# Norming and turning span 1 during span 0's picking, with 21 fetched rows moved to other stages

## The edit

Span 1's `x` is loaded during span 0's queries, behind the query tile 6. ScalarE squares it behind query tile 12 and takes the roots behind tile 26; VectorE makes the mean squares after side 7 of the picking and scales `x_in` after side 13. TensorE turns it right behind span 0's last query tile and score, in half banks ordered by channel tile, into banks 6, 7, 0 to 3, and 6, 7 again, so that bank 4 and 5 of the scores stay out of it; ScalarE evicts with the gain as its scale, and copies the last score only behind that. Span 0 has four places for scores, two of them in `by_token`, which span 1 alone uses. The stages "norm", "lora" and "turn" take no fetched rows any more (14), and span 0's own picking 35 in place of 42; "head" takes 2 more, "conv" 10, "w_out" 8, and the rest, 1, goes to the first dense segment.

```diff
--- before.py
+++ after.py
@@ -66,10 +66,9 @@
 
 N_ROWS = BLOCKS * 2 * PICKS
 U = N_ROWS // 2
-ROWS = {"norm": 6, "lora": 4, "turn": 4, "low": 8, "head": 28, "conv": 20, "scan": 68,
-        "gate": 4, "w_out": 14, "norm2": 8, "side": 40}
+ROWS = {"low": 8, "head": 30, "conv": 30, "scan": 68, "gate": 4, "w_out": 22, "norm2": 8, "side": 40}
 POINTS = 4
-OWN = [max(0, 3 * (i - POINTS) // 2 + 2) for i in range(HEADS * POINTS)]
+OWN = [max(0, 5 * (i - POINTS) // 4 + 2) for i in range(HEADS * POINTS)]
 assert OWN[-1] + sum(ROWS.values()) <= U
 
 
@@ -355,6 +354,8 @@
         q_T = [S[:, q0 + i * SPAN:q0 + (i + 1) * SPAN] for i in range(4)]
         sc = [S[:, q0 + 4 * SPAN + i * SPAN:q0 + 4 * SPAN + (i + 1) * SPAN].rearrange("p (b n) -> p b n", b=BLOCKS)
               for i in range(2)]
+
+        SCORES = [4, 2]
         t0 = q0 + 6 * SPAN
 
         def take(n):
@@ -379,7 +380,9 @@
         g_e = take(BLOCKS * PICKS)
         g_s, g_r = take(BLOCKS * HEADS), take(BLOCKS * HEADS)
 
-        by_token = take(3 * BLOCKS * PICKS).rearrange("p (a b k) -> p a b k", a=3, b=BLOCKS)
+        by_token = take(3 * BLOCKS * PICKS)
+        sc += [by_token[:, i * SPAN:(i + 1) * SPAN].rearrange("p (b n) -> p b n", b=BLOCKS) for i in range(2)]
+        by_token = by_token.rearrange("p (a b k) -> p a b k", a=3, b=BLOCKS)
         assert t0 <= S_COLS
 
 
@@ -468,6 +471,8 @@
         x_hi_made, x_lo_made = sem("x_hi_made"), sem("x_lo_made")
 
         NB8 = BLOCKS * 4
+        TURN_BANKS = (6, 7, 0, 1, 2, 3, 6, 7)
+        TURNED_OUT = [NB8, NB8 + KT]
         TK_SIDE = 5 * BLOCKS
         TK_HEAD = [6 * BLOCKS + len(EXPERTS), 6 * BLOCKS + len(EXPERTS) - 1]
         TK_SPAN = [SIDES * TK_SIDE + HEADS * n for n in TK_HEAD]
@@ -545,14 +550,17 @@
                     sp.wait_ge(fin_dve, FIN.after(n, "out"))
                     sp.dma_start(A["out"][n * P:(n + 1) * P, :], fin_block(span, b)).then_inc(stored, 16)
 
+            def load_x(span):
+
+                xs = A["x"][span * SPAN:(span + 1) * SPAN, :].rearrange("(b p) d -> b p d", p=P)
+                for b in range(BLOCKS):
+                    sp.dma_start(x_in[:, b, :], xs[b]).then_inc(x_loaded[b], 16)
+
             for span in range(SPANS):
                 rows = slice(span * SPAN, (span + 1) * SPAN)
-                if span:
-                    sp.wait_ge(acc_set, span * BLOCKS)
                 xs = A["x"][rows, :].rearrange("(b p) d -> b p d", p=P)
-                for b in range(BLOCKS):
-                    sp.dma_start(x_in[:, b, :], xs[b]).then_inc(x_loaded[b], 16)
                 if span == 0:
+                    load_x(0)
                     sp.dma_start(con[:, :], A["consts"]).then_inc(consts_in, 16)
                     sp.dma_start(vec[:, :], A["vecs"]).then_inc(consts_in, 16)
                     sp.dma_start(w2a2[:, :], A["w2a2"]).then_inc(consts_in, 16)
@@ -587,6 +595,9 @@
                         if span:
                             sp.wait_ge(turned2, 2 * NB8)
                         sp.dma_start(keys, A["keys"]).then_inc(keys_loaded, 16)
+                    if span == 0 and i == 6:
+                        sp.wait_ge(acc_set, BLOCKS)
+                        load_x(1)
 
             v_rows = A["peer_v"].rearrange("(e1 e2) d -> e2 e1 d", e2=NKEYS)
             for i, (kind, g, j) in enumerate(TILES):
@@ -651,6 +662,20 @@
                         mm = pe.transpose(banks[n][:, j * P:(j + 1) * P], src[:, b, k * P:(k + 1) * P], ident)
                     mm.then_inc(done, 1)
 
+            def turn_next():
+
+                pe.wait_ge(norm_dve, NORM1.after(2 * BLOCKS - 1, "scaled"))
+                for n in range(NB8):
+                    if n == 2:
+                        pe.wait_ge(*tile_taken(0, W_TILES + Q_TILES - 1))
+                    if n >= 6:
+                        pe.wait_ge(turned_out, NB8 + 2 * (n - 5))
+                    for k in (2 * n, 2 * n + 1):
+                        for b in range(BLOCKS):
+                            mm = pe.transpose(banks[TURN_BANKS[n]][:, k % 2 * SPAN + b * P:k % 2 * SPAN + (b + 1) * P],
+                                              x_in[:, b, k * P:(k + 1) * P], ident)
+                    mm.then_inc(turned, 1)
+
             def pair_mm(bank, lhsT, rhs, terms=1):
 
                 for h in range(PAIRS):
@@ -677,19 +702,19 @@
 
             for span in range(SPANS):
 
-                if span:
-                    pe.wait_ge(*tile_taken(span - 1, W_TILES + Q_TILES - 1))
-                    pe.wait_ge(score_out, span * SIDES)
-                turn(x_in, norm_dve, lambda b: NORM1.after(span * BLOCKS + b, "scaled"), turned)
-
-
-                pe.wait_ge(turned_out, NB8 * (span + 1))
+                if span == 0:
+                    turn(x_in, norm_dve, lambda b: NORM1.after(b, "scaled"), turned)
+                else:
+                    turn_next()
+                pe.wait_ge(turned_out, TURNED_OUT[span])
                 pe.wait_ge(pad_set, span + 1)
                 for j in range(3):
                     tile(span, j, j, lambda k: hT_v[:, k, :], WID)
 
 
                 pe.wait_ge(lora_split, 4 * (span + 1))
+                if span:
+                    pe.wait_ge(score_out, span * SIDES)
                 for n, (c0, c1) in enumerate(((0, P), (P, 2 * P), (2 * P, LORA))):
                     out = banks[4 + n][0:c1 - c0, 0:SPAN]
                     for k in range(KT):
@@ -996,11 +1021,23 @@
 
                 for b in range(BLOCKS):
                     act.wait_ge(x_loaded[b], 16 * (span + 1))
-                    if span:
-                        act.wait_ge(turned2_out, NB8 * span)
-
                     act.activation(yT[:, 8 * b:8 * b + 8, :], x_in[:, b, :].rearrange("p (k t) -> p k t", k=8),
                                    ACT.Square, accum_out=ssq[:, b:b + 1]).then_inc(norm_act, 1)
+
+            def roots(span):
+
+                for b in range(BLOCKS):
+                    act.wait_ge(norm_dve, NORM1.after(span * BLOCKS + b, "mean_sq") if span == 0 else 2 * len(NORM1) + b + 1)
+                    act.activation(rstd[:, b:b + 1], ssq[:, 2 + b:3 + b], ACT.Sqrt).then_inc(norm_act, 1)
+
+            def turn_next_out():
+
+                act.wait_ge(pad_saved, 1)
+                act.activation(hT_v[:, :, 0:PAD], h_pad[:, :, :], ACT.Copy).then_inc(pad_set, 1)
+                for k in range(KT):
+                    act.wait_ge(turned, NB8 + k // 2 + 1)
+                    act.activation(hT_v[:, k, PAD:PAD + SPAN], banks[TURN_BANKS[k // 2]][:, k % 2 * SPAN:(k % 2 + 1) * SPAN],
+                                   ACT.Copy, scale=v("norm_mix", k)).then_inc(turned_out, 1)
 
             def move_residual():
 
@@ -1012,11 +1049,8 @@
 
                 if span == 0:
                     squares(span)
-                for b in range(BLOCKS):
-                    act.wait_ge(norm_dve, NORM1.after(span * BLOCKS + b, "mean_sq"))
-                    act.activation(rstd[:, b:b + 1], ssq[:, 2 + b:3 + b], ACT.Sqrt).then_inc(norm_act, 1)
-
                 if span == 0:
+                    roots(0)
                     act.wait_ge(consts_in, 48)
                 else:
                     act.wait_ge(lora_mm, 3 * span + 1)
@@ -1108,8 +1142,6 @@
                         src = src.rearrange("p (h t) -> p h t", h=PAIRS)
                     else:
                         dst = {"B_t": B_t[q], "K_t": K_t[q], "V_t": V_t[q], "W": W_b[q], "rhs": rhs_b, "SA": SA_b}[name]
-                    if span and i < 4:
-                        act.wait_ge(pad_saved, span + 1)
                     act.activation(dst, src, ACT.Copy).then_inc(scan_act, 1)
                 if span == 0:
                     out_split_hi(2)
@@ -1136,9 +1168,9 @@
                 def score_copy(s):
                     n = span * SIDES + s
                     act.wait_ge(score_mm, n + 1)
-                    if s >= 2:
-                        act.wait_ge(pick, side_after(span, s - 2))
-                    act.activation(sc[s % 2], banks[4 + s % 2][:, 0:SPAN].rearrange("p (b n) -> p b n", b=BLOCKS),
+                    if s >= SCORES[span]:
+                        act.wait_ge(pick, side_after(span, s - SCORES[span]))
+                    act.activation(sc[s % SCORES[span]], banks[4 + s % 2][:, 0:SPAN].rearrange("p (b n) -> p b n", b=BLOCKS),
                                    ACT.Copy).then_inc(score_out, 1)
 
                 for i in range(Q_TILES):
@@ -1148,10 +1180,15 @@
                     act.activation(q_T[i % 4], banks[i % 4][:, 0:SPAN], ACT.Copy).then_inc(tile_out, 1)
                     if i % 2 == 0 and i:
                         score_copy(i // 2 - 1)
+                    if span == 0 and i == 12:
+                        squares(1)
+                    if span == 0 and i == 26:
+                        roots(1)
+                if span == 0:
+                    turn_next_out()
                 score_copy(SIDES - 1)
 
                 if span == 0:
-                    squares(1)
```

(68 more changed lines are left out.)

## The computation

```python
h    = rms_norm(x, norm_mix)
proj = h @ w_in                          # 2048 x 6144: r | k | v | B | C | xc
xw, xa, xg = (h + (token_shift(h) - h) * mu_lora[i] for i in range(3))
w_log = -softplus(-(w0 + tanh(xw @ w1) @ w2)) - 0.5
a     = sigmoid(a0 + (xa @ a1) @ a2)
g     = sigmoid(xg @ g1) @ g2            # w1, a1, g1: the low-rank weights, 288 columns
y_rwkv = group_norm(rwkv7_scan(r, decay, k, v, kk, a)) ... * g
y_conv = b_gate * causal_depthwise_conv(c_gate * xc, conv_w)
x  = x + concat(y_rwkv, y_conv) @ w_out
h2 = rms_norm(x, norm_ffn)
# 8 heads, two sides of 128 keys each
q  = h2 @ wq
s  = einsum(q, keys); top_s, top_i = top_k(s, 16)        # for each side
cand_s, cand_i = top_k(first side + second side, 16)     # of 256 candidates for each head
expert, gates  = e1 * 128 + e2, softmax(cand_s)          # 128 experts per token
x  = x + sum over k of gates[k] * gelu(h2 . u_tab[expert[k]]) * v_tab[expert[k]]
out = rms_norm(x, norm_final)
```

## The kernel as it stood

| | |
|---|---|
| time, median of 3 runs | 3846.07 us (3841.76 to 3855.5) |
| the profiled execution | 3849.52 us, span 3847.7 us |
| TensorE busy | 3469.6 us (90%) |
| VectorE busy | 2644.8 us (69%) |
| ScalarE busy | 838.4 us (22%) |
| GpSimd busy | 842.1 us (22%) |
| mean DMA rate | 279 GB/s |
| chain that ended last | PE 58%, DVE 23%, DMA 12%, issue 5% |

### Profiler output for the unedited kernel

How to read it: one execution, slowest core, us unless ns; L and a number is a source line. 1 busy time by engine, 2 the same in 40 slices (tenths; PEclk the granted TensorE clock), 3 DMA queues, 4 the chain that set the end, 5 groups by cost and what they waited for, 6 DMA issues and landing times.

```text
span 3847.7 us, 52712 instructions
## 1 busy us (share of the span) xinstructions
PE 3469.6 (90%) x22838; PEld 2940.3 (76%) x22838; DVE 2644.8 (69%) x3298; ACT 838.4 (22%) x1004; POOL 842.1 (22%) x516
## 2 busy tenths in 40 slices
PE   8999998993899976798997889999999999999898
PEld 6889977882788865546886778777778877887787
DVE  3874643799687379945998766666676666776645
ACT  2542223001121001101002422112222221212233
POOL 0000000223311023321221023333343333333300
PEclk9999999996999988899999999999999999999999
DMA  3432234788678777886887488889998988999854
GB/s 126 148 137 80 91 121 185 286 338 311 260 293 296 278 283 281 296 360 257 312 323 299 175 305 351 353 349 363 366 365 334 344 351 349 371 360 354 321 192 175
DMA packets 177255, 1071.69 MB, mean 279 GB/s; under 512 B 16256, under 2 KB 49152, under 8 KB 49408
## 3 DMA queue, kind: packets, MB, share of 16 engines
q0 software_dynamic: 73728, 536.90, 36.2%
q1 hardware_dynamic: 100992, 514.64, 35.8%
q10 hardware_dynamic: 2304, 16.78, 1.1%
HBM read 1047.29 MB, written 20.97 MB: 278 GB/s over the span
## 4 chain that ended last, share of the span: by engine, by line
PE 58%; DVE 23%; DMA 12%; issue 5%; ACT 2%; POOL 0%; DVEq 0%; SPq 0%; POOLq 0%; ACTq 0%
PE bank L882 22%; PE bank L638 12%; DVE gath L1264 7%; DMA gath<-in_peer_v,pick_i 5%; PE bank L660 4%; DMA ring<-in_peer_v 3%; DVE acc L1270 2%; PE bank L634 2%; PE bank L832 2%; PE bank L908 2%; PE bank L910 2%; PE bank L909 2%; PE bank L635 2%; PE bank L636 2%; DMA gath<-in_peer_u,pick_i 1%
## 5 line engine op out<-in xcount | busy, mean ns | idle before, releaser
L638 PE MATMUL bank<-hT,ring 128*128 128x256 f32 (+1 forms) x3680 | 810.9, 380 | 17.6 <-DVE hT L1359 16.2
L638 PEld LDWEIGHTS bank<-hT,ring 128*128 128x128 f32 x3680 | 695.1, 190 | 122.6 <-DVE hT L1359 16.9
L1770 POOL DMA_INDIRECT gath<-in_peer_v,pick_i x256 | 504.5, 1971 | 1056.9 <-DVE acc L1270 1006.0
L1770 POOL DMA_INDIRECT gath<-in_peer_u,pick_i x256 | 337.4, 1318 | 1727.3 <-DVE dots L1264 982.1
L1270 DVE SCALAR_TENSOR_TENSOR acc<-gath,gates,acc 128x2048 f32<-128x2048 f32 x256 | 601.3, 2349 | 86.1 <-DMA gath<-in_peer_v,pick_i 78.3
L882 PE MATMUL bank<-hT,ring 128*128 128x256 f32 x2656 | 598.5, 387 | 43.7 <-DVE S L1725 43.7
L1264 DVE CUSTOM_DVE_ANT_0 gath<-gath,h 128x2048 f32<-128x2048 f32 x256 | 582.8, 2290 | 56.5 <-DMA gath<-in_peer_u,pick_i 50.6
L882 PEld LDWEIGHTS bank<-hT,ring 128*128 128x128 f32 x2656 | 513.0, 194 | 123.4 <-DVE S L1725 47.1
L908 PE MATMUL bank<-S_r,yT_r 128*128 128x512 f32 x1024 | 404.2, 395 | 19.8 <-issue 8.4
L910 PE MATMUL bank<-S_r 128*128 128x512 f32 x1024 | 400.2, 391 | 0.0
L882 PE MATMUL bank<-hT,h 128*128 128x256 f32 x1440 | 328.6, 389 | 38.0 <-DVE S L1725 38.0
(11 more groups left out here) (278 smaller groups left out, 4517.0 us busy)
## 6 DMA issues: line engine op xcount, KB each, us to landing
ring<-in_w_in SPq DMA_DIRECT2D x96, 1024.0 KB, 4.8
ring<-in_peer_uT SPq DMA_DIRECT2D x83, 1024.0 KB, 9.5
ring<-in_peer_v SPq DMA_DIRECT2D x77, 1024.0 KB, 7.8
ring<-in_wq SPq DMA_DIRECT2D x64, 1024.0 KB, 6.3
h<-in_peer_v SPq DMA_DIRECT2D x51, 1024.0 KB, 7.8
h<-in_peer_uT SPq DMA_DIRECT2D x45, 1024.0 KB, 11.4
ring<-in_w_out SPq DMA_DIRECT2D x32, 1024.0 KB, 5.0
gate_scr<-yT ACTq DMA_DIRECT2D x16, 1024.0 KB, 3.9
```

The lines of the kernel that those rows point to most:

```text
L638: mm = pe.matmul(banks[i % 4][:, 0:n], ring[:, slot, k * P:(k + 1) * P], rhs(k), start=(k == 0), stop=(k == KT - 1))
L1770: pool.indirect_dma_start(gath[:, slot, :], None, A[("peer_u", "peer_v")[table]], bass.IndirectOffsetOnAxis(ap=pick_i[:, b, k:k + 1], axis ...
```

## On the chip

The kernel now needs 1.1% less time.

The changed kernel takes 3803.98 us (median of 5 runs, 3795.89 to 3814.59) against 3846.11 us before: 42 us less, a ratio of 0.9891 with a 95% interval of 0.9869 to 0.9912. The profiled execution's span went from 3847.7 to 3802.2 us.

What follows compares the result with a forecast made beforehand. The prediction took VectorE's picking to hold the end where the change acts, with TensorE almost idle; -54 + 4 + 15 + 2 = -33 us gave 3813 us, range 3788 to 3834.

Steps and rivals of the forecast that it cites:

- The start of the products: Span 1's low-rank products: claimed to start at about 937 us, 54 us earlier, with picking ending near 927 us.
- The clock and the last score: Lower TensorE clock and late copy of span 0's last score: claimed to cost 2 us together.
- The convolution's ten rows: Ten more fetched rows beneath TensorE-bound convolution work at 255 GB/s: claimed to cost 4 us, mostly at its end.
- The output projection's eight rows: Eight more fetched rows in the output projection: 8.4 MB at 397 GB/s, 21 us, of which 15 were charged.
- the wait: Output projection: claimed that TensorE already waited 15.76 us for a weight tile before the change.

## Looking back

### Why the forecast held, and which of its terms were off

**The main cause.** The time fell by 42 us because fewer fetched rows stand in VectorE's line ahead of span 1's low-rank products. In the kernel before, seven more rows in the picking and ten among norming and turning, 2.25 us each, 38 us, had to be finished before the first tiles could start. With the row tables alone changed, the products started 40 us earlier (950.8 us against 991.0) and the kernel took 3811 us, 34 us less. With the norming and turning alone hidden beneath the picking and the rows left where they were, it took 3842 us, 0.9994 of before (0.9983 to 1.0005), because TensorE, done early, then stood 62 us for VectorE. At the start of the products the hiding is worth 6 us with the rows where they were (991.0 to 985.1), and 16 us once they are moved (950.8 to 934.4), since norming, turning, evicting and the three tiles then no longer stand in line and only the split does. In the time neither is clear of the noise. The hiding behind moved rows is 7 us there (3811 to 3804), and the intervals of the two times overlap. In the traces it is 13 us at the second head's tiles and at the first product of the gate matrix, but 2.4 us at the end (3804.6 to 3802.2), because the dense part behind, where the two kernels do the same, took 1551 us in the trace with the tables alone and 1562 us in the other; all six traces lie between these two. What the hiding adds to the time stays open.

**The start of the products** was forecast 54 us earlier, from seven rows of 2.25 us off the picking and a split of 10 us as all that is left behind it. Measured were 56.6 us: picking ended at 924.0 us, where 927 was forecast, and the split of 10.3 us followed without a gap. That step was right, to 3 us.

**The clock and the last score** were put at 2 us. The score cost nothing: it was copied at 892.4 us, behind the eviction, and VectorE took it up at 899.9. The clock cost 2.8 us: after 9.9 us of idle time the products ran at a granted clock of 0.60 for 7 us, near the lower of the two levels, 1.2 of 2.4 GHz, and took 45.6 us against 42.8. TensorE was not idle there by chance; the tiles had been moved so far ahead that they ended 10 us before the split. Another 0.9 us went between the products and the second head's tiles.

**The convolution's ten rows** were put at 4 us and cost nothing: the lead was 52.9 us when its stage came and 53.0 at its last gating step. TensorE's matmuls bound that stage on both sides: in the 212 us up to this step they were busy 211.5 us before and after, while VectorE went from 110 to 132 us, and the transfers, in the middle 90 us of these, from 293 to 347 GB/s.

**The output projection's eight rows** are the term that was mis-sized: 15 us were forecast, from 8.4 MB at 397 GB/s with most of it charged to the path, and 3.2 us were measured. The step that failed is the wait. A step of 15.76 us for a weight tile, in the chain that ended last, was read as TensorE waiting that long, and so as a stage bound by its transfers. TensorE waited 0.94 us for that tile, as it still worked on the tile before while the transfer ran; for all weight tiles of the stage it waited 1.8 us before, and 5.1 us with eight rows more, which is the loss. VectorE, which takes the rows, was not counted at all: it had stood 34.06 us between its last row and the products that the second norm needs, and eight rows of 4.1 us each, at the pace of their gathers, left 4.17 us of that. With eight rows more again, and no such room left, the same stage grew by 24.8 us, although TensorE's products took as long as with eight rows fewer (110.4 us against 110.6): the rows themselves stood in line ahead of the second norm. That is near the 21 us which the forecast worked out from the bytes before it took 15 of them, but it is paid in another line.

The rate that the forecast took, 397 GB/s, was not far off: in the windows of this stage the transfers hold 419 to 422 GB/s at a DMA share of 1.01. The Trainium skill, DMA: Bandwidth & Descriptors, "Where 436 GB/s comes from", puts the ceiling of the sixteen ports into SBUF at 435 GB/s; this trace stays 3% below it. The same section of the Trainium skill has the memory side bind such transfers near 358 GB/s, beside a measurement of 425; here, with one core running, the windows show up to 422, and the measurement decides.

**One row more in the first dense segment** was not priced at all. From the second norm to the gate matrix the kernel lost 3.9 us (346.3 to 350.2 us). With eight rows fewer there, 18.6 us came back, 2.3 us each, up to where TensorE's tiles took over the chain. But with norming and turning alone hidden, and no row added there, the stretch took 348.7 us, so how much of the 3.9 us the one row cost stays open.

The sum of the forecast, 33 us, was below the 42 measured (45.5 between the two traces) mainly by the 12 us too much that the output projection was charged. The smaller misses nearly cancel, which is luck: the start came 2.6 us earlier than forecast and the convolution was charged 4 us too much, against 1.7 us too little for the losses in and just behind the products and 3.9 us that were not priced.

### What to carry to other kernels

When work is hidden beneath another engine, look at what else stands in the line that the consumer waits for: hiding alone gave 6 us at the consumer here and nothing that can be told in the time, as the fetched rows still stood in VectorE's line. Price work that is moved into a stage by the time to spare, up to the end of the stage, on the engine that takes it, and read from the engine's own timeline how long it stood for a transfer: a transfer's step in the chain is not that wait. Here the first eight rows cost 0.4 us each, the next eight 3.1. Moving an engine's work as early as possible had a price too: behind the tiles that ran early TensorE stood 9.9 us, and the lower clock cost the products 2.8 us.

### What the runs showed of the hardware

In the changed kernel, after 9.9 us without matmuls, TensorE started its low-rank products 0.85 us apart for each pair of 256 columns, in place of 0.43, and came back to 0.43 at 939.6 us, 5.2 us after it had started again. Sixteen DMA engines with weight loads and gathers side by side carried 419 to 422 GB/s, steadily over windows of 15 and 30 us, more than the 397 GB/s that a stretch near the change showed before. While the two ran side by side in the output projection of the kernel before, four rows taken between 1690 and 1706 us followed each other 4.97 us apart; each brought 1.05 MB, so the gathers had 211 GB/s, half of the whole.
